# Opening of a two-block kernel: x loaded in column halves around the first weights, half of its transposes inside the first product

## What was changed

x is loaded in two halves of its columns (each with all 256 tokens, 512 KB) instead of two halves of its tokens. The first is issued where the first token block was, the second behind the first weight half. The other constants move behind weight half two. The first four column blocks are transposed before the first product, each into a bank of its own; the transposes of the last four (eight instructions) stand inside the product's first half, behind its second chunk, and write two other banks. The second warm-up matmul is cut from 512 to 256 columns. ACT and DVE read the new places.

```diff
-TURNED = {"x": 0, "a": 4, "z": 8, "b": 12, "m": 16, "f": 20, "x2": 24, "mix": 28, "x3": 30}
+TURNED = {"x": 0, "a": 6, "z": 10, "b": 14, "m": 18, "f": 22, "x2": 26, "mix": 30, "x3": 32}
...
+    def x_turned(self, q):
+
+        return (self.at[f"xT{q}"][0], 0) if q < 4 else (self.at[f"xL{q // 2 - 2}"][0], 256 * (q % 2))
...
         for k in range(4):
-            other(f"xT{k}", "x_lo", k + 5)
+            other(f"xT{k}", "x_lo", k + 1)
+        for k in range(2):
+            use(f"xL{k}", (2 + k, "x_lo", 2 * k + 6))
...
     e.wait_ge(S["warm"], 1)
-    for _ in range(2):
-        e.matmul(bank[3][:, :], K.gate1b[:, 0:128], K.gate1b[:, 128:640], start=True, stop=True)
-    for t in range(2):
-        e.wait_ge(S[f"l_x{t}"], (32, 16)[t])
-        for k in range(4):
-            for c in range(2):
-                o, i = 256 * c + 128 * t, 512 * c + 128 * k
-                m = e.transpose(K.at[f"xT{k}"][0][:, o:o + 128], K.x[:, t, i:i + 128], C("ident"))
-            if t:
-                m.then_inc(S["turned"], 1)
-    dense("V0", 0, K.hh, K.hl, (lambda k: SPLIT["h"] + k + 1))
+    for n in (512, 256):
+        e.matmul(bank[3][:, 0:n], K.gate1b[:, 0:128], K.gate1b[:, 128:128 + n], start=True, stop=True)
+
+    def turn_x0(k):
+        b, o = K.x_turned(k)
+        for t in range(2):
+            m = e.transpose(b[:, o + 128 * t:o + 128 * t + 128], K.x[:, t, 128 * k:128 * k + 128], C("ident"))
+        if k < 4 or k % 2:
+            m.then_inc(S["turned"], 1)
+
+    def turn_late(c):
+        if c == 1:
+            e.wait_ge(S["l_x1"], 16)
+            for k in range(4, 8):
+                turn_x0(k)
+
+    e.wait_ge(S["l_x0"], 32)
+    for k in range(4):
+        turn_x0(k)
+    dense_half(0, K.hh, K.hl, 0, K.at["V0"], True, False, (lambda k: SPLIT["h"] + k + 1), turn_late)
+    dense_half(1, K.hh, K.hl, 1, K.at["V0"], False, True, (lambda k: SPLIT["h"] + k + 1))
...
     for q in range(8):
-        e.wait_ge(S["turned"], TURNED["x"] + q % 4 + 1)
-        if q > 3:
-            e.wait_ge(S["x_lo"], SPLIT["h"] + q - 3)
-        e.activation(K.hh[:, q, :], K.at[f"xT{q % 4}"][0][:, 256 * (q // 4):256 * (q // 4) + 256], ACT.Copy,
-                     scale=V("g_mix", q)).then_inc(S["x_hi"], 1)
+        e.wait_ge(S["turned"], TURNED["x"] + (q if q < 4 else 2 + q // 2) + 1)
+        b, o = K.x_turned(q)
+        if o:
+            e.wait_ge(S["x_lo"], SPLIT["h"] + q)
+        e.activation(K.hh[:, q, :], b[:, o:o + 256], ACT.Copy, scale=V("g_mix", q)).then_inc(S["x_hi"], 1)
...
-        e.scalar_tensor_tensor(out=K.hl[:, q, :], in0=K.at[f"xT{q % 4}"][0][:, 256 * (q // 4):256 * (q // 4) + 256],
+        b, o = K.x_turned(q)
+        e.scalar_tensor_tensor(out=K.hl[:, q, :], in0=b[:, o:o + 256],
...
-            e.dma_start(K.cst[:, CW["ident"]:NCST], A["cst"][:, CW["ident"]:NCST]).then_inc(S["l_cst"], 16)
+            e.dma_start(K.x[:, :, 512:1024], x[:, :, 512:1024]).then_inc(S["l_x1"], 16)
...
-    e.dma_start(K.x[:, 0, :], A["x"][0, 0:128, :]).then_inc(S["l_x0"], 16)
-    e.dma_start(K.x[:, 1, :], A["x"][0, 128:256, :]).then_inc(S["l_x1"], 16)
+    x = A["x"][0].rearrange("(t p) n -> p t n", p=128)
+    e.dma_start(K.x[:, :, 0:512], x[:, :, 0:512]).then_inc(S["l_x0"], 16)
     e.dma_start(K.vec[:, 0:NVEC], A["vecs"]).then_inc(S["l_vec"], 16)
...
     for h in K.halves:
         load(h)
+        if h.i == 1:
+            e.dma_start(K.cst[:, CW["ident"]:NCST], A["cst"][:, CW["ident"]:NCST]).then_inc(S["l_cst"], 16)
```

## What the kernel has to compute

```python
def rmsnorm(x, g):
    xf = x.astype(jnp.float32)
    y = xf * lax.rsqrt(jnp.mean(xf * xf, axis=-1, keepdims=True) + EPS)
    return (y * g.astype(jnp.float32)).astype(x.dtype)
...
def first_block(x, norm_mix_g, w_in, ...):
        h = rmsnorm(x, norm_mix_g[l])                      # x: 1 x 256 x 1024
        proj = jnp.einsum('bsd,dc->bsc', h, w_in[l])       # w_in: 1024 x 7168
        ...                                                # gating, convolution, projections, feed-forward
# second_block: modulation, mLSTM and attention heads, 32 experts (about 200 MB of weights)
```

## The kernel as it stood

| | us |
|---|---|
| median of 3 runs | 1003.87 (1002.82 to 1003.92) |
| profiled execution | 1001.12 |
| its span in the trace | 999.2 |
| PE busy | 971.4 (97%) |
| DVE busy | 566.9 (57%) |
| ACT busy | 413.9 (41%) |
| chain that ended last | PE 77%, DMA 9%, DVE 8%, ACT 3%, issue 2% |

### Its profile

The page is one execution under the profiler, slowest core; times in us unless marked ns, Lnnn a source line. Parts: engine busy times, 40 slices in busy tenths (PEclk is TensorE's granted clock), DMA queues, the critical chain, the costliest instruction groups (busy, mean ns, idle before and its releaser), DMA issues.

```text
span 999.2 us, 12464 instructions
## 1 busy us (share of the span) xinstructions
PE 971.4 (97%) x4936; PEld 635.6 (64%) x4936; DVE 566.9 (57%) x880; ACT 413.9 (41%) x647; POOL 83.8 (8%) x72
## 2 busy tenths in 40 slices
PE   8999999999999999989999999999999999899986
PEld 6888888887888888879988534343434343334432
DVE  5677767898989976776986522322323232223222
ACT  7734553445454444666685322222322222122223
POOL 0122003313322030010000000000000000000000
PEclk9999999999999999999999999999999999999999
DMA  9987559986777875545558999999999999999995
GB/s 329 391 306 259 178 170 360 325 292 217 279 255 279 314 270 189 198 159 197 178 198 332 381 417 423 428 429 440 424 439 426 429 433 436 426 425 427 425 424 234
DMA packets 73600, 328.35 MB, mean 329 GB/s; under 512 B 4812, under 2 KB 4976, under 8 KB 61120
## 3 DMA queue, kind: packets, MB, share of 16 engines
q1 hardware_dynamic: 71504, 323.68, 82.6%
q0 software_dynamic: 1888, 3.54, 1.4%
q10 hardware_dynamic: 144, 0.26, 0.1%
HBM read 326.39 MB, written 1.07 MB: 328 GB/s over the span
## 4 chain that ended last, share of the span: by engine, by line
PE 77%; DMA 9%; DVE 8%; ACT 3%; issue 2%; SPq 0%; DVEq 0%; ACTq 0%
PE bank L1095 19%; PE bank L1122 9%; DMA er<-in_w_experts 8%; PE bank L602 6%; PE bank L605 6%; PE bank L599 6%; PE bank L683 4%; PE bank L785 4%; PE bank L1064 3%; DVE wlo L1743 3%; PE bank L687 2%; PE bank L790 2%; PE bank L1134 2%; PE bank L659 2%; PE bank L656 2%
## 5 line engine op out<-in xcount | busy, mean ns | idle before, releaser
L1095 PE MATMUL bank<-er,XT 128*64 128x512 f32 x1024 | 236.1, 600 | 6.6 <-DMA er<-in_w_experts 6.3
L1743 DVE TENSOR_TENSOR wlo<-raw,whi 128x2048 fp32r<-128x2048 f32 x88 | 201.3, 2296 | 68.7 <-ACT whi L1208 68.7
L1208 ACT ACTIVATE whi<-raw 128x2048 fp32r<-128x2048 f32 x88 | 167.0, 1911 | 76.3 <-PE bank L605 33.0
L1095 PEld LDWEIGHTS bank<-er,XT 128*64 128x64 f32 x1024 | 70.4, 137 | 141.6 <-issue 133.7
L1122 PE MATMUL bank<-er,HT 128*64 128x512 f32 x496 | 112.3, 594 | 1.0 <-DMA er<-in_w_experts 1.0
L599 PE MATMUL bank<-whi,hh 128*128 128x512 f32 x224 | 87.9, 393 | 1.4 <-ACT whi L1215 1.4
L602 PE MATMUL bank<-wlo,hh 128*128 128x512 f32 x224 | 87.3, 390 | 0.2 <-DVE wlo L1752 0.2
L605 PE MATMUL bank<-whi,hl 128*128 128x512 f32 x224 | 87.3, 390 | 0.0
L1645 ACT ACTIVATE Y<-bank 64x512 fp32r<-64x512 f32 x62 | 36.6, 591 | 113.9 <-DVE bank L2446 113.1
L683 PE MATMUL bank<-f,whi 128*128 128x512 f32 x224 | 79.4, 399 | 0.0
L1122 PEld LDWEIGHTS bank<-er,HT 128*64 128x64 f32 x496 | 35.1, 137 | 68.4 <-issue 67.5
(11 more groups left out here) (385 smaller groups left out, 1578.1 us busy)
## 6 DMA issues: line engine op xcount, KB each, us to landing
er<-in_w_experts SPq DMA_DIRECT2D x27, 2048.0 KB, 39.4
er<-in_w_experts SPq DMA_DIRECT2D x49, 1024.0 KB, 9.2
er<-in_w_experts SPq DMA_DIRECT2D x12, 4096.0 KB, 34.4
raw<-in_w_in SPq DMA_DIRECT2D x41, 1024.0 KB, 6.2
er<-in_w_experts SPq DMA_DIRECT2D x8, 5120.0 KB, 28.7
raw<-in_w_ff SPq DMA_DIRECT2D x32, 1024.0 KB, 5.8
raw<-in_w_ada SPq DMA_DIRECT2D x24, 1024.0 KB, 5.8
raw<-in_w_out SPq DMA_DIRECT2D x8, 1024.0 KB, 7.3
```

Source lines behind the costliest of these rows:

```text
L1095: m = e.matmul(b[64 * w:64 * w + 64, :], K.XT[:, j % 5, k, :], K.weights(i)[:, o:o + 512], start=k == 0, stop=k == 7)
L1208: e.activation(whi[K.ring(n)][:, :], raw[h.raw][:, :], ACT.Copy).then_inc(S["hi"], 1)
L1743: e.tensor_tensor(wlo[K.ring(n)][:, :], raw[h.raw][:, :], whi[K.ring(n)][:, :].bitcast(F32), ALU.subtract).then_inc(S["lo"], 1)
```

## Expected

The prediction took the first weights' arrival to bound the opening: minus 1.6 plus 1.17 plus 0.3, about minus 0.1 to 0.2 us, passed on by TensorE. It forecast 1003.7 us, range 1001.7 to 1005.6 us.

## On the chip

Run time stayed within half a per cent, up by 0.21%.

The changed kernel takes 1004.69 us (median of 10 runs, 1003.94 to 1007.14), the kernel before 1003.22 us (1001.44 to 1003.93) beside it: ratio 1.0021, 95% interval 1.0012 to 1.0029. It is slower, by about 2 us as the ratio has it and by 1.5 us between the two medians; that lies just over the 0.2% that the prediction took as its bound, and the interval reaches to both sides of it. The traced execution of the changed kernel has a span of 1002.3 us, 3.1 us more than that of before.

A forecast was written before the change was run, and what follows sets the result against it.

The forecast's parts named there:

- TensorE's clock: Opening: shorter warm-up with a gap behind leaves the lower clock; two chunks at half rate cost 2.7 us, time 1006.4 us.
- The first weights land 1.6 us earlier: Before the first product: 512 KB of x and one issue fewer ahead, first weight piece near 6.75 us, product start near 7.4.
- Eight transposes inside the product cost 1.17 us: Product's first half: eight transposes formerly in TensorE's idle time now add 1.17 us, from 2.34 us for sixteen.
- The second half stalls 0.3 us: Product's second half: late high parts (1.57 us), alternating with DVE's low parts, precede the second weight half's pieces; stall 0.3 us.
- TensorE passes the opening's loss on to the end: Whole span: TensorE, busy for 97% of it, passes on the opening's sum, about minus 0.1 to 0.2 us.

## Looking back

### Why the prediction was wrong

The main cause is twofold. With half of the transposes moved into the product, TensorE has too little to do before it, and its clock is at the lower level when the product runs: the first two chunks (six matmuls each) took 4.94 us in place of 3.35, 1.59 us lost in the traced pair (one traced execution of each kernel). And the last four column blocks of x are split in alternation by two engines, so that the second weight half comes late: 1.26 us. Without both, the gap before the product filled with three idle matmuls and a bank given to each of the four late column blocks, the ratio to the kernel before was 1.0003 (0.9994 to 1.0013), against 1.0021 (1.0012 to 1.0029) as changed. Either edit alone does in its trace what it was meant to, but the ratio stayed at 1.0017 (1.0008 to 1.0026) with the gap filled and at 1.0024 (1.0012 to 1.0036) with the four banks. On top of the other each counts: the four banks took the mean time from 1004.32 to 1002.95 us, the filled gap from 1005.26 to 1002.95 us. Why each did so little by itself isn't shown; in both traces of one edit alone the clock also fell near 252 us, behind a gap of 2.2 us that every kernel has, and some 1.5 us went there.

Forecast were 1003.7 us and no difference; measured were 1004.69 us and slower by 0.21%. The step that failed is TensorE's clock, which the sum put at nothing. The sum came to minus 0.1 to 0.2 us for the opening, the traced pair to plus 2.97 us. Of the 3.1 us between them the clock makes 1.59, the stall of the second weight half 0.96, the earlier start that came out smaller 0.82 and the third and fourth chunk 0.11 us; the transposes cost 0.38 us less than forecast. Point by point:

- *The first weights land 1.6 us earlier.* Mis-sized: 0.78 us in the traced pair, and between 0.2 us later and 0.8 us earlier than the 8.38 us of before over five traces with the new order. The saving in bytes came: when ACT took the first piece, 2.05 MB had moved in the kernel before and 1.54 MB in the changed one. But the sum took over the rates of the kernel before, by which 1.54 MB would have been in at 7.0 us. From 4 to 8 us the mean rate was 257 to 310 GB/s in the five traces with the new order, 326 to 357 in three with the old. A part of that is the small vectors, which now pass in the first of these microseconds (160 packets under 512 B in it, 16 in the kernel before, where they pass in the next). The rate stays lower behind them, and the size of the packets alone doesn't make it, since 2 KB packets move at 389 GB/s from 8 us on in the same trace. Whether the order of the transfers does wasn't tried.
- *Eight transposes inside the product cost 1.17 us.* The mechanism was right, the size too large: 0.79 us. That uses up all that the earlier start gave.
- *The second half stalls 0.3 us.* Right in its place and in its mechanism (the two engines alternate two by two, ahead of the second half's pieces), wrong in size: 1.26 us. The sum of 1.57 us for the four high parts (ACT's share of the split) was read from rows in which they ran back to back; with each waiting for its neighbour in the bank they took 3.04 us (13.86 to 16.90). With a bank for each they took 1.57 us, and the stall was gone.
- *TensorE's clock.* Left out of the sum, and named only as the strongest way to the other side, 2.7 us at a small chance. This is the step that failed: the clock was at the lower level in all four traces of kernels with the late transposes and nothing in the gap, and cost 1.59 us in the traced pair. Of the cause given for it, a shorter warm-up with a gap behind it, the gap was right and the warm-up wrong: with the warm-up put back to full length alone the kernel took 1.0030 times the time before (1.0018 to 1.0042), and the clock still fell, behind 2.20 us of idling. What the traces point to is the work between the warm-up and the product: before, sixteen transposes followed on the warm-up without a gap until 7.68 us, and the idle stretch was 1.37 us; after, eight end at 6.39 us and 1.89 us follow idle. Three matmuls into a bank that nobody reads kept the product at the higher level (0.23 us between starts); together with the four banks they brought it there from the fourth matmul on; the same three in the kernel before changed nothing (0.9997, 0.9987 to 1.0008). The Trainium skill, "TensorE: Matmul & The Clock Gate", section "What's actually happening", says that "the default state is throttled, and activity releases the throttle"; the traces agree, 0.43 us between starts behind the idle stretch and 0.23 us where it was filled.
- *TensorE passes the opening's loss on to the end.* Right: 2.97 us at the sixth chunk, 3.02 us at the start of the expert stage, 3.1 us at the end of the span. In six of the eight traces the way from the sixth chunk to the expert stage takes 544.1 to 544.3 us, whatever the opening; the other two are those with the further fall of the clock near 252 us.

What stays open: how the 2 us of the timed loss divide between clock and stall. The traces give 1.59 and 1.26 us for one execution, but the clock's part differs between the four traces that have it (1.3 to 2.2 us), and each of these is one execution of another kernel. How often the clock falls in the opening isn't known either: the mean granted clock over ten timed runs of the changed kernel is 0.9947, and the same over thirty of the kernel before, but that figure can miss a fall, as the last section shows.

### What to carry to other kernels

Work that fills a wait before the first product is not free to move: it may be what keeps TensorE's clock up, so before moving it, look at what the engine would do between warm-up and product, and if that becomes idle, fill it. An earlier load is worth only the part that its own rate leaves: when transfers are put in a new order, the rates of the old order, microsecond by microsecond, don't carry over (0.78 us of 1.6 came). When two engines read in turn from shared banks, price the alternation (3.04 us), not the sum of one engine's instructions (1.57 us).

### What the runs showed of the hardware

An idle stretch of 1.9 us behind eight short transposes was enough for the clock to fall for about 3 us (with the four banks, behind 2.8 us of idling, for about 6 us), where 1.4 us behind sixteen was not. Behind one and the same gap of 2.2 us near 250 us, in a stretch that the change doesn't touch, the clock fell to 0.50 in two traces of eight: one trace without a fall doesn't show that a gap is harmless.

The granted clock in the view by stretches can miss a fall: with the loads put back the row from 11 to 12 us reads 1.00, while the matmul starts in it lie 0.42 to 0.43 us apart, and four records are counted where the full level has five or six. The distance of the starts tells the level. The Trainium skill, "TensorE: Matmul & The Clock Gate", section "Seeing it yourself", says that the clock's events in the profile have been seen to be unreliable; this row agrees.
